# Input projection of a decoder layer: VectorE takes small attention steps ahead of weight splitting, and the last steps are placed unevenly

## The chip, the cores and the metric

One core of a Trainium2 chip runs the whole kernel. The metric is the time of one execution on the device in microseconds. The engines are TensorE (PE, with its weight loads shown as PEld), VectorE (DVE), ScalarE (ACT), GpSimd (POOL) and SyncE (SP). Each runs its own list of instructions in order; they wait for one another by semaphores. DMAs are issued by SP and POOL, a few by ACT.

## The reference, cut to what matters

One step of a one-layer decoder for 512 prompt rows and 32 sample rows (8 sequences of 4 tokens). Both pass through one input projection:

```python
z = jnp.einsum('btd,de->bte', x, w_in) + b_in
m_qk, m_v, m_o, m_i, m_f, n_q, c_k, c_v, s_k, s_v, w_k, w_v, n_g = split_columns(z)
```

The columns feed an mLSTM group (its q and k go through a causal convolution of width 4 and a SiLU) and a sparse attention group with three branches: compressed keys, 16 selected blocks of 64 keys, and a window of 512. For the sample rows, keys and values of the 2048 past positions lie in pages that a page table names:

```python
kv_past = cache_nsa_kv[page_table].reshape(dec_b, n_pages * PAGE_SIZE, 4, N_KV_HEADS, HEAD_DIM)
p_c = masked_softmax(s_c, dist_c >= 0, (-1,))
score = jnp.where(blk == cur, jnp.inf, jnp.where(blk < cur, imp, -jnp.inf))
top_s, top_i = lax.top_k(score, top_k)
```

The importance `imp` of a block is the sum of the compressed probabilities over it. Then follow the output projection, a layer norm, a gated FFN with its own convolution, and a second layer norm.

## The kernel before, in words

The input projection has 27 tiles of 128 output columns. A tile is eight k-steps of 128 input columns; in a k-step TensorE multiplies three times two halves of the rows (L1881, L1883), because each fp32 factor is split into a high and a low part: high times high, high times low, low times high. The high part of tile n's weights is a rounding copy by ScalarE (`split_hi`, L495), the low part a subtraction by VectorE (`split_lo`, L498) that waits for it. The high part of tile n + 2 waits until TensorE has used that of tile n. TensorE starts a tile when its low part is there and when the result of two tiles before has been taken out of PSUM: by VectorE (`rows_out`, L1166, tiles 1 to 10 and 23 to 26), by ScalarE into a convolution that VectorE does (`conv_rows`, then `rows_conv`, L1153 to L1160, then `silu`, tiles 11 to 18), or by ScalarE with a sigmoid (`sigmoid_rows`, L813, tiles 0 and 19 to 22).

The attention of the 32 sample rows is woven into this projection, for TensorE would else have no work that depends on the page stream. It is written as a list of small steps, `decode_halves`: a step (g, i, h) belongs to beat i of group g (four sequences each; i = -4 to -1 are the window, 0 to 15 the pages, four pages to a beat). While group g streams its pages, the previous group p = g - 1 goes through its softmaxes. The table `HALVES` (`halves_of_tiles`, L184) gives each tile its steps and each step its place k: TensorE does the step between k-step k and k + 1. The first 80 steps lie five to a tile in tiles 5 to 20, at k = 0, 2, 3, 5 and 7; the last 23, which have no more pages, lie four to a tile in tiles 21 to 26, at k = 0, 2, 4 and 6.

All engines read the same table, each from its own loop over the tiles. SP and POOL issue the DMAs of a step (pages L553, values L581) at tile n, SP then the weights of tile n + 4 (L614). ScalarE does the steps of tile n + 1 in turn n: after the high part of weights n + 2 the first of them, then sigmoid or convolution rows of tile n, then the second, SiLU, and the rest. VectorE does the steps of tile n in turn n, ahead of the low part of weights n + 2 and of the rows or convolution of tile n. That low part and these rows can't start before TensorE has finished tile n. Of the steps, those with work for VectorE are few: `past_scores` (L1275, L1278; adds a bias to the scores of 16 pages and frees a PSUM bank), `window_max` and `window_probs` (L1266), `compressed_max` and `compressed_probs` (L1243 to L1295), `select` (L1302 to L1315, the choice of blocks) and `selected_probs` (L1322), `out_rows` (L1326) and `to_mix` (L1332). Between them ScalarE does the exponentials (`selected_exp`, L873, is one) and the copies of transposed tiles (L826 keys, L868 importances, L881 probabilities). A bundle of TensorE's step (`next_bank`) takes one of two PSUM banks in turn and so waits for whoever empties it. TensorE's lines here: L1925 window keys, L1933 page keys, L1945 compression, L1956 scores, L1964 scores of the new keys, L1995 window probabilities, L1999 outputs, L2033 selected probabilities.

Of the kernel before, what the change touches and what calls it, by code (L numbers as in the profile page):

```python
# [34 lines left out]
ZT = 27  # L35
# [10 lines left out]
FIRST, TAIL = 5, 21  # L46
# [91 lines left out]
def decode_halves():  # L138

    for g in range(GROUPS + 1):  # L140
        for i in range(-SG, SG * QUADS):
            for h in range(2):
                if g < GROUPS or h == 1 or i == -SG:
                    yield g, i, h
    yield GROUPS + 1, -SG, 1
    yield GROUPS + 1, 1 - SG, 1
# [41 lines left out]
def halves_of_tiles():  # L188

    body = [x for x in decode_halves() if x[0] < GROUPS]  # L190
    tail = [x for x in decode_halves() if x[0] >= GROUPS]
    out = [[] for _ in range(ZT)]
    for n, x in enumerate(body):
        t = len(body) // (TAIL - FIRST)
        out[FIRST + n // t].append(((0, 2, 3, 5, 7)[n % t], x))
    for n, x in enumerate(tail):
        out[TAIL + n // 4].append(((0, 2, 4, 6)[n % 4], x))
    return out


HALVES = halves_of_tiles()


def layer(nc, a):
    with ExitStack() as ctx:
# [925 lines left out]
        def _(dve):  # L1131
# [232 lines left out]
                    to_mix(p - 1)  # L1364

            for n in range(ZT):
                for _, half in HALVES[n]:
                    decode_half(*half)
                if n == 4:
                    rows_out(n)  # L1370
                    sample_queries()
                if n + 2 < ZT:
                    split_lo(dve, n + 2)
                if n == Z_G:
                    dve.wait_ge(consts, NCONST)
                    gates_in()
                if (Z_NQ <= n < Z_MQ or n >= Z_MV) and n != 4:
                    rows_out(n)
                if Z_MQ <= n < Z_MQ + 8:
                    rows_conv(n - Z_MQ)  # L1380
                if n == 1:
                    gate_sums()
                if n == 2:
                    gate_maxima()
                    table_rows()
                if n == 3:
                    gate_columns()

            def token_columns(i):
                dve.wait_ge(tok_t, 3 * i + 1)  # L1390
# [231 lines left out]
            for c in range(2):  # L1622
                dve.wait_ge(sd_int, c + 1)
                out = inter.rearrange("p (t c) d -> p c t d", c=2)[:, c]
# [964 lines left out]
```

## Time and profile before

| | |
|---|---|
| time before, median of 3 runs | 925.68 us (924.83 to 926.03) |
| the profiled execution | 931.38 us |
| its span, first to last instruction | 929.4 us |
| mean granted TensorE clock | 0.938 |
| PE busy | 865.3 us (93%) |
| DVE busy | 594.2 us (64%) |
| ACT busy | 406.0 us (44%) |
| POOL busy | 134.6 us (14%) |

The input projection with the woven attention ends near 290 us of the span; the prompt's attention, the mLSTM, the output projection and the FFN follow. The profile is of one execution. Busy time of matmuls is modelled from pipelined instructions, so PE's 93% doesn't say that PE works at its peak; what shows are its waits and the clock that it was granted.

### The profile page before, as it was taken

The numbers are of one execution on the slowest core, as the hardware profiler recorded it, in microseconds if no ns is written. First come the engines' busy times: TensorE is split into PE (matmuls) and PEld (weight loads), VectorE is DVE, ScalarE is ACT, GpSimd is POOL, SyncE is SP. The second block draws the span as 40 slices with busy tenths as digits, with TensorE's granted clock in tenths as the row PEclk, the third lists the DMA queues.
The fourth block names the chain that finished last, engine by engine and source line by source line (L and its number), as shares of the span: only waits on it lengthen the run. The fifth ranks groups of instructions, "written<-read, shape, count | busy, mean of one in ns | idle before, by whom it ended". The sixth has DMA issues, their size and how long they took to land.

```text
span 929.4 us, 20070 instructions
## 1 busy us (share of the span) xinstructions
PE 865.3 (93%) x7843; PEld 784.5 (84%) x7843; DVE 594.2 (64%) x1227; ACT 406.0 (44%) x769; POOL 134.6 (14%) x248
## 2 busy tenths in 40 slices
PE   6999989898988899897889999999999999999994
PEld 6998878777877666665769999999999999999993
DVE  4622336541433687877887678888888888755556
ACT  4332345543523233477233355655555556222213
POOL 2022213253432200000010011111111111000000
PEclk9999989899989577999689999999999999999997
DMA  9267686677566000000214245222222222223212
GB/s 325 71 214 241 228 282 216 211 229 229 154 213 227 2 1 1 1 1 8 98 47 130 89 159 181 92 92 81 80 92 91 92 85 73 91 80 94 87 58 96
DMA packets 54888, 112.46 MB, mean 121 GB/s; under 512 B 7089, under 2 KB 32466, under 8 KB 54282
## 3 DMA queue, kind: packets, MB, share of 16 engines
q1 hardware_dynamic: 47074, 90.54, 29.7%
q0 software_dynamic: 6528, 17.83, 6.2%
q10 hardware_dynamic: 1192, 2.81, 0.8%
q8 instruction: 62, 1.02, 0.4%
q14 instruction: 32, 0.26, 0.1%
HBM read 105.54 MB, written 12.40 MB: 127 GB/s over the span
## 4 chain that ended last, share of the span: by engine, by line
PE 80%; DVE 10%; issue 4%; DMA 2%; ACT 2%; POOLq 2%; POOL 0%; ACTq 0%; SPq 0%; DVEq 0%
PE q L1883 32%; PE q L1881 29%; PE q L2204 2%; PE q L2220 2%; PE q L2230 2%; PE q L1945 1%; POOLq L517 1%; DVE xt L1428 1%; PE q L1933 1%; DMA arena<-in_pool 1%; PE q L2294 1%; DVE xt L1441 1%; PE q L1999 1%; PE q L1956 1%; PE q L2194 1%
## 5 line engine op out<-in xcount | busy, mean ns | idle before, releaser
L498 DVE TENSOR_TENSOR wring_r<-wring,whi_r 128x1024 fp32r<-128x1024 f32 (+1 forms) x101 | 120.2, 1191 | 162.3 <-ACT whi_r L495 162.0
L1881 PE MATMUL q<-arena_r,whi_r 128*128 128x256 f32 x712 | 212.4, 298 | 11.9 <-DVE wring_r L498 8.9
L1883 PE MATMUL q<-arena_r,whi_r 128*128 128x288 f32 (+1 forms) x712 | 214.1, 301 | 0.0
L1883 PE MATMUL q<-arena_r,wring_r 128*128 128x288 f32 (+1 forms) x712 | 213.7, 300 | 0.0
L1881 PE MATMUL q<-arena_r,wring_r 128*128 128x256 f32 x712 | 202.8, 285 | 0.0
L495 ACT ACTIVATE whi_r<-wring 128x1024 fp32r<-128x1024 f32 (+1 forms) x101 | 104.4, 1035 | 212.9 <-PE q L1883 212.5
L1883 PE MATMUL q<-xt_r,whi_r 128*128 128x290 f32 (+1 forms) x552 | 166.1, 301 | 0.0
L1881 PEld LDWEIGHTS q<-arena_r,whi_r 128*128 128x128 f32 x712 | 137.4, 193 | 23.4 <-DVE wring_r L498 8.9
L1881 PE MATMUL q<-xt_r,whi_r 128*128 128x256 f32 x552 | 157.0, 284 | 0.0
L1881 PEld LDWEIGHTS q<-arena_r,wring_r 128*128 128x128 f32 x712 | 137.5, 193 | 0.0
L1883 PEld LDWEIGHTS q<-arena_r,whi_r 128*128 128x128 f32 x712 | 137.5, 193 | 0.1
L1883 PEld LDWEIGHTS q<-arena_r,wring_r 128*128 128x128 f32 x712 | 137.2, 193 | 0.0
L1881 PEld LDWEIGHTS q<-xt_r,whi_r 128*128 128x128 f32 x552 | 106.4, 193 | 0.0
L1883 PEld LDWEIGHTS q<-xt_r,whi_r 128*128 128x128 f32 x552 | 106.1, 192 | 0.0
L987 ACT ACTIVATE whi<-q 128x128 f32<-128x128 f32 (+3 forms) x64 | 24.9, 436 | 67.3 <-PE q L2230 67.2
L553 POOL DMA_DIRECT2D arena<-in_pool x64 | 34.7, 542 | 132.3 <-PE q L1945 66.1
L826 ACT ACTIVATE mixt<-q 128x512 f32<-128x512 f32 x40 | 23.9, 598 | 68.0 <-PE q L1933 56.9
L1883 PE MATMUL q<-zt_r,whi_r 128*128 128x288 f32 x176 | 51.9, 297 | 0.0
L1881 PE MATMUL q<-zt_r,whi_r 128*128 128x256 f32 x176 | 49.0, 280 | 0.0
L763 POOL COPY smem<-zt 128x2 f32<-128x2 f32 x42 | 8.8, 211 | 247.1 <-ACT zt L1097 247.1
L581 POOL DMA_DIRECT2D arena<-in_pool x64 | 34.4, 537 | 53.8 <-issue 25.1
L1096 ACT ACTIVATE zt<-cst,sm 128x512 f32<-128x512 f32 x42 | 30.5, 727 | 26.5 <-DVE cst L1800 26.5
(458 smaller groups left out, 1564.0 us busy)
## 6 DMA issues: line engine op xcount, KB each, us to landing
wring<-in_w_up SPq DMA_DIRECT2D x42, 512.0 KB, 3.4
wring<-in_w_in SPq DMA_DIRECT2D x27, 512.0 KB, 5.0
arena<-in_pool SPq DMA_DIRECT2D x64, 192.0 KB, 3.5
arena<-in_pool POOLq DMA_DIRECT2D x64, 192.0 KB, 4.3
wring<-in_w_down SPq DMA_DIRECT2D x24, 448.0 KB, 3.2
arena<-in_pool SPq DMA_DIRECT2D x64, 64.0 KB, 2.2
arena<-in_pool POOLq DMA_DIRECT2D x64, 64.0 KB, 2.6
wring<-in_w_out SPq DMA_DIRECT2D x8, 512.0 KB, 7.1
```

Of the source, the lines that this page charges most:

```text
L495: return eng.activation(out, src, ACT.Copy)
L498: return eng.tensor_tensor(out, src, hi.bitcast(F32), ALU.subtract)
L553: eng.dma_start(pages[:, o % PAGE_RING, :], rows[k][:, 0:384]).then_inc(pg_land[o % PAGE_RING], 16)
L581: eng.dma_start(home[:, s, :], rows[s][:, 384:512]).then_inc(land, 16)
L826: act.activation(skt[i % SG], t, ACT.Copy).then_inc(nd_te, 1)
L987: act.activation(ptb[:, m % 2, g, 0:w], bank[4 + g][:, 0:w], ACT.Copy).then_inc(np_te, 1)
L1096: act.activation(u[:, 2:514], t[:, 0:T], ACT.Identity, bias=b, scale=-1.0)
L1881: pe.matmul(out[:, 0, 0:HALF], w, x[:, 0:HALF], start=(kk == 0 and n == 0), stop=(end and n == 2))
L1883: mm = pe.matmul(out[:, 1, 0:width - HALF], w, x[:, HALF:width], start=(kk == 0 and n == 0), stop=(end and n == 2))
L2204: return pe.matmul(bank[6][p, 128 * j:128 * j + 128], v, probs, start=start, stop=stop, skip_group_check=True)
L2220: mm = pe.matmul(bank[g][:, 0:w], q_of(GQ * g + j, i), zt[64 * g:64 * g + 64, (Z_SK, Z_WK)[k], 0:w], start=True, stop=True)
L2230: mm = pe.transpose(bank[4 + g][:, 128 * kk:128 * kk + 128], pb[:, m % 3, g, 128 * kk:128 * kk + 128], ident)
```

## The change

VectorE's loop does in turn n the steps of tile n + 1, as ScalarE does already: those at k = 0, 1 or 2 ahead of the low part of weights n + 2 and of the rows or convolution of tile n, the others behind these. And the last 23 steps are placed by a list of their own, 5, 4, 2, 5, 4 and 3 to a tile, for all engines.

```diff
-    for n, x in enumerate(tail):
-        out[TAIL + n // 4].append(((0, 2, 4, 6)[n % 4], x))
+    places = [(0, 1, 3, 5, 7), (0, 2, 4, 7), (4, 6), (0, 1, 3, 5, 7), (0, 2, 4, 6), (0, 2, 4)]
+    order = iter(tail)
+    for n, at in enumerate(places):
+        out[TAIL + n] = [(k, next(order)) for k in at]
     return out
...
             for n in range(ZT):
-                for _, half in HALVES[n]:
+                steps = HALVES[n + 1] if n + 1 < ZT else []
+                soon = [half for at, half in steps if at <= 2]
+                for half in soon:
                     decode_half(*half)
                 if n == 4:
                     rows_out(n)
...
                 if n == 3:
                     gate_columns()
+                for _, half in steps[len(soon):]:
+                    decode_half(*half)
```

In the tail the second group's steps move so: its `compressed_max` from tile 22, k = 0, to 21, k = 7; `compressed_probs` from 22, k = 4, to 22, k = 2; TensorE's importances from 22, k = 6, to 22, k = 4; `select` from 23, k = 0, to 22, k = 7; `selected_exp` from 23, k = 2, to 23, k = 4; `selected_probs` from 23, k = 4, to 23, k = 6; TensorE's first selected probabilities from 23, k = 6, to 24, k = 0. From tile 25 on the places are as before.

## Rows read from the trace of the kernel before

**Rows 1.** The page, part 4: the chain that ended last, shares by engine.
```profile
PE 80%; DVE 10%; issue 4%; DMA 2%; ACT 2%; POOLq 2%; POOL 0%; ACTq 0%; SPq 0%; DVEq 0%
```
**Rows 2.** PE's waits, 40 to 290 us: line and releaser, us in total, times, longest.
```profile
PE q L1964 <- DVE smem L1275: 4.3, 1, 4.3
PE q L2033 <- DVE smem L1322: 4.0, 1, 4.0
PE q L1925 <- DVE smem L1278: 3.4, 1, 3.4
PE q L1933 <- DMA arena<-in_pool: 2.6, 3, 1.5
PE q L1995 <- DVE arena L1266: 2.2, 1, 2.2
PE q L1999 <- DMA arena<-in_pool: 0.8, 1, 0.8
```
**Rows 3.** Stretches: length, busy of PE, PEld, DVE, ACT, POOL; PEclk; DMA share; GB/s.
```profile
128.80:135.70 6.90, 5.44 (x25) 5.44 (x26) 1.41 (x3) 1.50 (x9) 0.55 (x1) 0.51 0.91 373
...
166.40:173.20 6.80, 4.78 (x24) 4.45 (x28) 1.90 (x8) 3.65 (x5) 0.00 (x0) 0.50 0.34 129
...
197.10:200.50 3.40, 3.40 (x34) 3.07 (x37) 0.00 (x0) 0.39 (x1) 2.00 (x4) 0.50 0.64 204
200.50:227.80 27.30, 24.59 (x373) 19.72 (x364) 6.59 (x10) 11.83 (x22) 10.91 (x21) 1.00 0.76 231
227.80:234.70 6.90, 6.48 (x55) 5.35 (x59) 0.79 (x1) 2.46 (x3) 1.68 (x4) 0.51 0.63 160
...
258.50:265.40 6.90, 5.82 (x36) 5.15 (x37) 4.27 (x10) 1.77 (x4) 0.28 (x1) 0.51 0.52 198
```
**Rows 4.** VectorE in order of time: start, us, instruction, idle before and its releaser.
```profile
123.52 1.23 DVE L498 TENSOR_TENSOR wring_r<-wring,whi_r 128x1024 fp32r<-128x1024 f32 x1 [4.44 <-ACT whi_r L495]
...
129.39 0.61 DVE L1275 TENSOR_SCALAR smem<-q,arena 128x384 f32<-128x384 f32 x1
129.92 0.28 DVE L1278 TENSOR_TENSOR smem<-q,arena 128x128 f32<-128x128 f32 x1
...
163.30 0.19 DVE L1302 MAX8 dsc<-zt 128x8 f32<-128x32 f32 x1
...
167.62 0.75 DVE L1275 TENSOR_SCALAR smem<-q,arena 128x512 f32<-128x512 f32 x1
```
**Rows 5.** TensorE in order of time: the scores that `past_scores` reads.
```profile
123.01 1.07 PE L1956 MATMUL q<-mixt,arena 128*32 128x512 f32 x8
...
160.90 1.06 PE L1956 MATMUL q<-mixt,arena 128*32 128x512 f32 x8
```
**Rows 6.** ScalarE in order of time: its copy of the first group's importances.
```profile
155.46 0.20 ACT L868 ACTIVATE zt<-q 128x32 f32<-128x32 f32 x1 [2.00 <-PE q L2020]
```
**Rows 7.** A stretch of bare projection in tile 23, columns as in rows 3.
```profile
250.80:255.50 4.70, 4.70 (x40) 4.52 (x36) 4.33 (x16) 3.53 (x5) 2.15 (x4) 1.00 0.48 141
```
**Rows 8.** GpSimd in order of time: a pair of page loads.
```profile
162.08 1.15 POOL L553 DMA_DIRECT2D arena<-in_pool  x2 [1.07 <-issue]
```
**Rows 9.** DMA issues, 158 to 170 us: count, KB each, median us to landing.
```profile
arena<-in_pool POOLq DMA_DIRECT2D x4, 192.0 KB, 5.8
```
**Rows 10.** GpSimd's longest wait, 182 to 230 us, columns as in rows 2.
```profile
POOL arena L581 <- issue: 10.2, 5, 2.3
```
**Rows 11.** ScalarE in order of time, tiles 22 and 23.
```profile
249.01 0.20 ACT L868 ACTIVATE zt<-q 128x32 f32<-128x32 f32 x1 [3.50 <-PE q L2020]
...
249.83 1.06 ACT L495 ACTIVATE whi_r<-wring 128x1024 fp32r<-128x1024 f32 x1 [0.46 <-PE q L1883]
250.91 1.28 ACT L813 ACT_TABLE_LOAD   x1
252.21 0.69 ACT L813 ACTIVATE zt<-q,col 128x512 f32<-128x512 f32 x1
...
256.49 2.03 ACT L873 ACTIVATE smem<-smem,sm 128x2080 f32<-128x2080 f32 x1 [2.12 <-DVE sm L1315]
```

## The prediction

> **What bounds the kernel now.** I read the chain of work that ended last first: 80% of it is TensorE (PE), so time is saved only where PE stands still or runs slowly [rows 1]. The change touches the input projection alone, so the second view is PE's list of waits from 40 to 290 us. It has six entries: four waits for VectorE (4.3, 4.0, 3.4 and 2.2 us, 13.9 together) and four short ones for DMAs under two lines (2.6 and 0.8 us) [rows 2]. No wait is for weights. The third view is the granted clock. Behind each wait for VectorE lies a stretch at 1.2 GHz, half of the full 2.4, and a fifth lies behind the DMA waits; elsewhere the projection runs at full clock [rows 3]. PE's work takes double time there, so half of its busy time is lost: 5.44/2 = 2.7 us behind the wait of 3.4, 4.78/2 = 2.4 behind that of 4.3, 3.40/2 = 1.7 behind that of 2.2, 5.82/2 = 2.9 behind that of 4.0, and 6.48/2 = 3.2 behind the DMA waits. The four sites thus cost
>
> - A, tile 13, page keys behind `past_scores` (L1278): 3.4 + 2.7 = 6.1
> - B, tile 16, `new_scores` behind `past_scores` (L1275): 4.3 + 2.4 = 6.7
> - C, tile 18, window probabilities (L1266): 2.2 + 1.7 = 3.9
> - D, tile 23, selected probabilities (L1322): 4.0 + 2.9 = 6.9
>
> 23.6 us in all. That is the most the change can give by its own mechanism.
>
> The fourth view, VectorE's order of time, says why PE waits. At A, VectorE stood idle for 4.4 us until 123.5, did the low part of weights, then the convolution; `past_scores` ran at 129.4 with no idle time ahead of it [rows 4], although PE had issued the scores it reads at 123.0 and finished 1.1 us later [rows 5]. It waited for its place in VectorE's order and for nothing else. At B `select` starts at 163.3, again straight behind the convolution, and `past_scores` at 167.6 straight behind it [rows 4]; what `select` reads was there from 155.7 (ScalarE's copy, 155.46 + 0.20 [rows 6]) and the scores from 162.0 (160.90 + 1.06 [rows 5]).
>
> **The change, part by part.** No instruction is added to or removed from VectorE; the sample attention's steps keep their order among themselves. VectorE now does the steps of tile n+1 during its turn n, those placed at k <= 2 ahead of the low part of weights n+2 and of the rows or convolution of tile n. For the steps at k > 2 nothing changes against those, since they already came behind the rows of tile n. SP and GpSimd go by the same table, but the tail steps that issue DMAs (the values of the sample attention) stay in tiles 21, 22 and 24, in the same order, so no transfer is moved past a weight load: no cost.
>
> *Price of the early place.* Low parts and rows may now wait for a step's input. Six steps wait for work of the tile in hand (tiles 8, 13, 15, 16, 21 and 22). The deadline is PE's start of the next tile. One k-step takes 4.70/6 = 0.78 us of PE (36 weight loads, six per k-step), a bare tile 6.3 [rows 7], so a step at k = 2 leaves five k-steps, 3.9 us and the tile's other steps, for a low part of 1.2 us [rows 4]. In A the low part ends at 124.1 + 0.9 + 1.2 = 126.2, when the convolution could start before. Tightest is tile 22 (at D): 1.0 us or more to spare. I take 0; bounds 0 and 1.2 for each of the six.
>
> *A.* `past_scores` runs at 124.1 to 125.0, before PE asks at 126.8 (130.2, when `past_scores` ended [rows 4], less the wait of 3.4). The convolution waits for ScalarE anyway. Gain 6.1; bounds 0 and 6.1.
>
> *B.* `select` runs from 155.7 to 160.0, `past_scores` from 162.0 to 162.8, and PE asks at 164.1 (167.62 + 0.75 [rows 4], less 4.3). The wait goes, and the next one appears: 2.0 us later (two k-steps and the small products) PE turns the pages of the next beat, at 166.1. Half of these are issued by GpSimd from 162.08, the second of the pair at about 162.7, and its pages take 5.8 us to land in this stretch: 168.5 [rows 8, 9]. So PE waits 2.4 us for a DMA, hidden until now by its longer wait. The nearest row is C's: 2.2 us of waiting were followed by 3.4 us of half clock that cost 1.7; I take that here too. Gain 6.7 - 2.4 - 1.7 = 2.6; bounds 0 (all goes into the DMA) and 6.7.
>
> *C.* The probabilities need only ScalarE's exponentials and now come ahead of low part and convolution; the wait goes. But from 182 to 230 us GpSimd's idle time ahead of value loads is mostly issue, 10.2 us in five cases, not PE [rows 10]: it issues as fast as it can, and the DMA waits of the second view are PE's for the pages at the end of that stretch. PE comes 3.9 us sooner to the same late pages and waits there longer. I take 0; bounds 0 and 3.9.
>
> *D, with the new places of the tail*, in the profile's own times, as if A to C had not moved. `select` moves from k = 0 of tile 23 to the end of tile 22, the probabilities to k = 6 of 23, PE's first use to k = 0 of 24. ScalarE copies the importances at 249.01 [rows 11], seven k-steps into tile 22; now it is five, 1.6 us sooner: 247.6 with its 0.2. PE never waited for the probabilities behind them [rows 2]; it now asks 1.6 us sooner, and they come 0.9 sooner, because their exponentials no longer stand behind sigmoid rows (0.69 and a short second part [rows 11]): at most 0.7 late, and I take nothing. PE asks for them at about 246.9, so they are there by 247.6 at the latest, and the low part of weights 23, now behind them, by 248.8: 1.0 us or more before tile 22 ends (249.8, when ScalarE splits the next weights [rows 11]). `select` takes 4.3 (163.30 to 167.62 [rows 4]): done at 251.9. ScalarE has split weights by 250.9, loads its table to 252.2, and its exponentials (2.03 and 0.2) end at 254.4; VectorE's probabilities follow at once, and PE asks at about 257. So the wait goes. What is late next is ScalarE: these exponentials now stand ahead of the sigmoid rows of tile 22, and PE may not start tile 24 before those: 254.4 + table load 1.28 + 0.9 = 256.6, against PE's 249.8 + 0.4 of products + 6.3 = 256.5 [rows 7, 11]; with the semaphores some 0.5 of a wait. Gain 6.9 - 0.5 = 6.4; bounds 0.3 and 6.9.
>
> On the table load, the row has 1.28 us, and the sigmoid starts 0.02 us behind it [rows 11]. The Trainium skill ("ScalarE: Activation LUTs", What ACT_TABLE_LOAD costs) adds a drain of about 1.38 us to each switch. By the row the sum above stands. By the page two switches' drains, 2.8 us, would fall ahead of tile 24, and D's gain would be near 3.6, the sum near 12.3. The trace shows no such gap, so I stay with the row.
>
> **Sum.** 6.1 + 2.6 + 0 + 6.4 = 15.1 us. The profiled execution took 931.38 us (span 929.4); with the change 916.3. The timed runs' median is 925.68, 5.7 below the profiled one, so 925.7 - 15.1 = 910.6. Behind the projection the order of work is unchanged, and I take that it simply begins sooner.
>
> **The rivals.**
>
> 1. *All four sites go and the pages keep up* (the pages of B land earlier, GpSimd has slack without a profiler): 925.7 - 23.6 = 902; with half of C, 904. For: the timed runs are already 5.7 faster than the profiled one. Against: GpSimd's issue-bound stretch. Chance 0.13.
> 2. *D comes back at tile 24*: ScalarE, behind `select` and two table switches, is some 3 us late with the sigmoid rows, and the clock falls again (3.4). D gives 6.9 - 3.0 - 3.4 = 0.5, in all 9.2: 916.5. For: only 0.1 us lies between the two times above. Against: every term is from rows. Chance 0.14.
> 3. *The page stream paces PE and the clock goes with it.* With C's wait gone PE meets several waits of about 1 us for pages from 200 to 228. If these held the clock at 1.2 GHz through that stretch, its 24.6 us of PE work [rows 3] would cost up to 24.6 more; at half of that stretch, 12.3, less the 3.9 of slack that C gives: -8.4, in all 6.7: 919. For: the DMA waits of 222 to 228 were followed by 6.9 us of half clock. Against: at half clock PE stops waiting. Chance 0.11.
> 4. *Slower: the low parts come too late.* Place: the six tiles whose early step awaits work in hand. It decides when such a step's input comes over 1.0 us later than worked out above (tile 22), or over 2.7 us (the others: 3.9 less the low part). Price: the low part's 1.2 us and a stretch of half clock, 3.4, in each: 6 x 4.6 = 27.6 against 15.1, so 938. For: VectorE idles up to 4.4 us ahead of low parts, so it does work close to ScalarE's heels [rows 4]. Against: PE has not one wait for low parts in these tiles today. Chance 0.07.
> 5. *The change doesn't do what it says*: the moved steps wait for their inputs as long as before. Against: both `past_scores` and `select` ran without idle time ahead of them. 925.7, chance 0.05.
>
> **How the numbers follow.** The forecast, 12 to 18 us of gain, has 0.50; with rivals 1, 2 and 3 that makes faster 0.88, the same 0.05 (rival 5), slower 0.07 (rival 4). Within 0.2% (1.9 us) a measurement of this kernel can't be told from no change. The range must leave out at most 0.2: from 904 (most of rival 1 is inside) to 920 (rivals 2 and 3 are inside).
>
> **What would show each step right or wrong.** Right: PE's list of waits from 40 to 290 us no longer has L1278, L1275, L1266 and L1322 of VectorE, or has them under 1 us; half-clock stretches at tiles 13 and 23 are gone; the wait for pages (L1933) has grown, by about 2.4 at tile 16 and by 3 to 4 from tile 19 on; at tile 24 PE waits under 1 us for ScalarE. VectorE's `past_scores` of A starts within 1 us of PE's scores. The projection ends near 274 us in place of 289. Wrong: PE waits for weights' low parts (L498) at the head of a tile, or for sigmoid rows over 2 us, or the time saved by 290 us is lost again in the prompt's attention.

## The result, and the profile after

The changed kernel takes 918.8 us (916.52 to 921.19, 5 runs) against 925.63 us (924.72 to 926.03, 5 runs) before: a ratio of 0.9931, interval 0.9907 to 0.9954. It is faster, by 6.8 us (0.7%, and the interval leaves out 1); 15.1 had been forecast.

The shares of the chain that ended last, to set beside [rows 1]: PE has 77% in place of 80, DMAs and SP's queue have 4 and 2 in place of 2 and 0.

```profile
PE 77%; DVE 9%; issue 4%; DMA 4%; SPq 2%; ACT 1%; POOLq 1%; POOL 0%; ACTq 0%; DVEq 0%
```

PE's waits from 40 to 290 us, as in [rows 2]. All four waits for VectorE are gone, and no wait for a low part (L500) has come. What stands there is DMA: pages (L1939) 8.7 us in place of 2.6, values (L2005) 4.5 in place of 0.8. (The third line lies behind the projection.) The wait for sigmoid rows at L1887 is 0.2 us; the forecast had 0.5.

```profile
PE q L1939 <- DMA arena<-in_pool: 8.7, 9, 2.0
PE q L2005 <- DMA arena<-in_pool: 4.5, 3, 3.0
PE q L2226 <- DVE zt L1170: 1.2, 1, 1.2
PE q L1887 <- ACT zt L817: 0.2, 1, 0.2
```

The stretches that answer to [rows 3]: site A in tile 13, site B in tile 16, the end of the page stream, and tile 24. At A TensorE now works all 9 us at full clock. Half clock is left behind the pages of tile 16, at the end of the page stream, and behind a wait in tile 24.

```profile
116.00:125.00 9.00, 9.00 (x126) 7.50 (x125) 3.82 (x8) 2.25 (x3) 2.88 (x4) 1.00 0.92 284
162.40:169.30 6.90, 5.76 (x51) 4.97 (x52) 3.22 (x11) 1.16 (x3) 1.08 (x2) 0.51 0.49 148
220.40:227.30 6.90, 5.96 (x53) 5.20 (x52) 0.00 (x0) 1.59 (x2) 1.07 (x2) 0.51 0.70 182
250.00:257.00 7.00, 4.27 (x44) 3.66 (x42) 2.14 (x3) 1.24 (x2) 2.15 (x4) 1.00 0.75 271
257.90:264.80 6.90, 6.57 (x68) 5.72 (x72) 0.00 (x0) 0.60 (x1) 2.67 (x5) 0.75 0.74 249
```

VectorE in order of time at A, which answers to the head of [rows 4]: `past_scores` (its second instruction is now L1280) comes ahead of the low part (L500) and of the convolution (L1155), and waits for PE's scores alone.

```profile
124.49 0.62 DVE L1277 TENSOR_SCALAR smem<-q,arena 128x384 f32<-128x384 f32 x1 [5.08 <-PE q L1962]
125.03 0.28 DVE L1280 TENSOR_TENSOR smem<-q,arena 128x128 f32<-128x128 f32 x1
125.22 1.22 DVE L500 TENSOR_TENSOR wring_r<-wring,whi_r 128x1024 fp32r<-128x1024 f32 x1
126.55 0.58 DVE L1155 TENSOR_SCALAR mixt<-mixt,col 128x568 f32<-128x568 f32 x1
```

**Where each site's gain went.** ScalarE's split of weights (L497, before L495) starts once per tile, in nearly every tile just when TensorE sets the buffer free, so its start is a mark. Item n is the weights of tile n, and item n + 2 is split when tile n is done: tile 13 lies between the marks of items 14 and 15. The table gives how far the marks' lead over the one profiled execution of the kernel before grew over each site, in us. The 2nd and 3rd profile are those of e15_change_again and e18_change_beside below.

| site (marks) | forecast | profile | 2nd | 3rd |
|---|---|---|---|---|
| A (items 14 to 15) | 6.1 | 6.0 | 6.0 | 6.0 |
| B (17 to 18) | 2.6 | 1.1 | 3.3 | 4.7 |
| C (18 to 23) | 0 | 0.1 | 2.7 | 2.7 |
| D (23 to 26) | 6.4 | 0.3 | -1.1 | 1.2 |
| lead at item 26 | | 7.2 | 10.7 | 13.5 |
| lead at the last item | 15.1 | 10.2 | 12.6 | 13.5 |

B differs because both its page waits and the clock behind them do: waits of 3.1, 1.9 and 1.5 us in tile 16, with about 6.9, 3.4 and 0 us at half clock. The first profile's stretch is shown above (0.51); the same 162.40 to 169.30 us in the 2nd and the 3rd have

```profile
162.40:169.30 6.90, 6.55 (x92) 6.08 (x93) 4.45 (x12) 2.86 (x7) 1.08 (x2) 0.75 0.69 191
162.40:169.30 6.90, 6.49 (x102) 5.78 (x103) 5.11 (x14) 4.00 (x8) 2.00 (x4) 1.00 0.76 234
```

A came out each time, and D never. D was first won (5.7 us from item 24 to 25 in all three profiles) and then lost from item 25 to 26: 5.4, 6.8 and 4.5 us. PE in order of time in tile 24, in the first profile, shows where: the outputs of the selected blocks stand twice before values that have not landed.

```profile
252.87 0.64 PE L2005 MATMUL q<-arena,cst 128*32 128x128 f32 x16 [0.95 <-DMA arena<-in_pool]
258.23 1.08 PE L2005 MATMUL q<-arena,cst 128*32 128x128 f32 x16 [3.01 <-DMA arena<-in_pool]
```

**What is late, and why.** SP's queue in order of time, the eight loads that hold the values c0 and c2 (c numbers a group's blocks of values, four loads each, one per sequence; SP issues the even ones, GpSimd the odd ones); first before, then after:

```profile
250.03 5.95 SPq L581 DMA_DIRECT2D arena<-in_pool  x8
```

```profile
243.82 7.05 SPq L583 DMA_DIRECT2D arena<-in_pool  x8
```

And ScalarE in order of time, its exponentials of the selected blocks and the DMA that it issues behind them; first before, then after:

```profile
256.49 2.03 ACT L873 ACTIVATE smem<-smem,sm 128x2080 f32<-128x2080 f32 x1 [2.12 <-DVE sm L1315]
256.50 0.75 ACTq L944 DMA_DIRECT2D relrow<-relone  x1
```

```profile
245.34 2.04 ACT L875 ACTIVATE smem<-smem,sm 128x2080 f32<-128x2080 f32 x1
245.36 0.75 ACTq L946 DMA_DIRECT2D relrow<-relone  x1
```

That DMA copies the bias table of the prompt's attention within DRAM, one row per head into 128 (2.62 MB). Before, the exponentials waited for VectorE's `select`, and the copy, next in ScalarE's order, left at 256.50, when SP's eight loads (250.03 to 255.98) were all issued. Now it leaves at 245.36, in the middle of them, and its packets run from 247.0 to 266.1. From last issue to landing c0 took 3.04 us before and 6.44 after, c2 1.82 and 7.56.

### The profile page after: what moved, and what is told of

The parts are those of the page before. It is cut to its first block, busy times and chain, and to the rows that moved or that the text cites. A ratio compares the mean times of both kernels' runs of the same rounds, so it can differ in the third digit from the quotient of the medians.

```text
span 919.2 us, 20072 instructions
## 1 busy us (share of the span) xinstructions
PE 854.8 (93%) x7843; PEld 774.7 (84%) x7843; DVE 594.1 (65%) x1227; ACT 407.3 (44%) x771; POOL 134.6 (15%) x248
## 4 chain that ended last, share of the span: by engine, by line
PE 77%; DVE 9%; issue 4%; DMA 4%; SPq 2%; ACT 1%; POOLq 1%; POOL 0%; ACTq 0%; DVEq 0%
PE q L1889 31%; PE q L1887 29%; DMA arena<-in_pool 4%; PE q L2226 2%; PE q L2210 2%; PE q L1951 2%; DVE xt L1434 2%; PE q L2236 1%; PE q L1939 1%; POOLq L519 1%; SPq L583 1%; DVE xt L1447 1%; PE q L2200 1%; SPq L519 1%; PE q L2300 1%
## 5 line engine op out<-in xcount | busy, mean ns | idle before, releaser
L1887 PE MATMUL q<-arena_r,whi_r 128*128 128x256 f32 x712 | 211.3, 297 | 12.2 <-DVE wring_r L500 9.0
L1887 PE MATMUL q<-arena_r,wring_r 128*128 128x256 f32 x712 | 201.5, 283 | 0.0
L497 ACT ACTIVATE whi_r<-wring 128x1024 fp32r<-128x1024 f32 (+1 forms) x101 | 104.3, 1034 | 215.2 <-PE q L1889 214.6
L500 DVE TENSOR_TENSOR wring_r<-wring,whi_r 128x1024 fp32r<-128x1024 f32 (+1 forms) x101 | 120.1, 1190 | 119.8 <-ACT whi_r L497 119.5
L1887 PE MATMUL q<-xt_r,whi_r 128*128 128x256 f32 x552 | 156.2, 283 | 0.0
L1887 PEld LDWEIGHTS q<-arena_r,whi_r 128*128 128x128 f32 x712 | 136.2, 191 | 23.5 <-DVE wring_r L500 9.0
L1887 PEld LDWEIGHTS q<-arena_r,wring_r 128*128 128x128 f32 x712 | 136.1, 191 | 0.0
L1889 PEld LDWEIGHTS q<-arena_r,wring_r 128*128 128x128 f32 x712 | 135.8, 191 | 0.0
L1887 PEld LDWEIGHTS q<-xt_r,whi_r 128*128 128x128 f32 x552 | 105.7, 191 | 0.0
L989 ACT ACTIVATE whi<-q 128x128 f32<-128x128 f32 (+3 forms) x64 | 24.5, 435 | 62.8 <-PE q L2236 62.8
L1887 PE MATMUL q<-zt_r,whi_r 128*128 128x256 f32 x176 | 49.0, 280 | 0.0
```

The lines of the kernel that those rows point to most:

```text
L497: return eng.activation(out, src, ACT.Copy)
L500: return eng.tensor_tensor(out, src, hi.bitcast(F32), ALU.subtract)
L989: act.activation(ptb[:, m % 2, g, 0:w], bank[4 + g][:, 0:w], ACT.Copy).then_inc(np_te, 1)
L1887: pe.matmul(out[:, 0, 0:HALF], w, x[:, 0:HALF], start=(kk == 0 and n == 0), stop=(end and n == 2))
L1889: mm = pe.matmul(out[:, 1, 0:width - HALF], w, x[:, HALF:width], start=(kk == 0 and n == 0), stop=(end and n == 2))
```

## The experiments

Theory: the copy, let go 11 us sooner by the wait that went, slows the values and takes D's gain; the page stream, paced by the engines that issue it, takes what B and C win. Rivals: the values are issued too late; the bytes pace the pages; the new places of the last steps, not VectorE's order, do what was seen. "Lead" below is that of ScalarE's mark over the kernel before. Runs of one paragraph shared a chip unless said; the median before was 924.1 to 926.8 us on the five chips. The diffs are against the changed kernel.

**The two parts alone.** `e1_order` has VectorE's new order with the old places of the last steps; `e2_places` the new places with VectorE's old order.

```diff
 # e1_order
-    places = [(0, 1, 3, 5, 7), (0, 2, 4, 7), (4, 6), ...]
-    for n, at in enumerate(places):
-        out[TAIL + n] = [(k, next(order)) for k in at]
+    for n, x in enumerate(tail):
+        out[TAIL + n // 4].append(((0, 2, 4, 6)[n % 4], x))
 # e2_places
-                steps = HALVES[n + 1] if n + 1 < ZT else []
-                soon = [half for at, half in steps if at <= 2]
-                for half in soon:
+                for _, half in HALVES[n]:
...
```

> VectorE's new order alone, with the tail's old places. Theory: the waits of tiles 13, 16 and 18 go as in the changed kernel (5.7 and 1.1 us kept by tiles 14 and 17, nothing from tile 18), and tile 23 keeps its wait for selected probabilities of about 4 us. As the new places gave back in tile 24 all they had won, this kernel should be as fast as the changed one: 919 us, ratio to before 0.993. Rival (the tail's places carry a part of the gain): 921 to 924, nearer to before.

> The tail's new places alone, with VectorE's old order. Theory: the wait of tile 23 (4.0 us) and its half clock go, but the values of the second group come late at tile 24, because ScalarE issues the 2.6 MB table copy (L944) sooner, ahead of them: waits for DMAs at L1999 of 3 to 4 us in tile 24; ratio to before 0.998 to 1.001. Rival (D is worth 6.4 us as forecast, and the loss in tile 24 comes only because PE arrives earlier from tiles 13 to 18): 919 us, 0.993.

Measured: e1_order 917.28 us, ratio 0.9893 (0.9849 to 0.9938); e2_places 928.48 us, 1.0008 (0.9976 to 1.0039). The order alone gives the whole gain, the places alone nothing. PE's waits in e2_places, 40 to 290 us: those for VectorE at B, A and C (the last 2.2 us at L1997) stayed, and the values cost 5.4.

```profile
PE q L2001 <- DMA arena<-in_pool: 5.4, 4, 3.0
PE q L1966 <- DVE smem L1277: 4.3, 1, 4.3
PE q L1927 <- DVE smem L1280: 3.3, 1, 3.3
```

D was won and lost there as in the change: 5.7 us of lead at tile 23, lost again at tile 24, though PE came no earlier from tiles 13 to 18. That was the theory of e2_places, and its rival is out. PE's waits in e1_order, 40 to 290 us: VectorE's selected probabilities cost 1.9 us in place of 4.0, and the values 6.7, one wait of 4.8 among them.

```profile
PE q L2003 <- DMA arena<-in_pool: 6.7, 4, 4.8
PE q L1937 <- DMA arena<-in_pool: 6.6, 10, 1.1
PE q L2037 <- DVE smem L1322: 1.9, 1, 1.9
```

Its copy left at 240.6, and c2 took 8.22 us; in e2_places the copy left at 249.5, and c0 and c2 took 7.39 and 7.78. So either part alone brings the collision, since either lets `selected_exp`, and with it the copy, go early against the values. The places turn VectorE's 1.9 us (about 4 had been expected) into none, and cost some at the head of the prompt's attention: PE waits 1.1 us for VectorE there in the kernel before and in every run with the old places, 2.5 in every run with the new ones.

**The copy moved.** `e3_copy_later` issues it one tile later, `e4_copy_early` in tile 6 (63.8 us); both shared the chip of the two above. `e5_copy_lull` puts it in tile 20, behind the page stream, and `e6_no_copy` leaves it out (the prompt's attention then has an unshifted bias); these two ran on a second chip.

```diff
-                if n == TAIL + 1:
+                if n == TAIL + 2:      # e3_copy_later; 6 in e4_copy_early; TAIL - 1 in e5_copy_lull
                     act.wait_ge(rel_out, 16)
                     act.dma_start(relrow.ap(), relone.ap()...)
 # e6_no_copy: these three lines go, and
-            sp.wait_ge(rel_out, 32)
+            sp.wait_ge(rel_out, 16)
-                return bass.AP(tensor=relrow, offset=127 + first, ap=[[NREL - 1, 128], [128 * NREL, H], [1, n]])
+                return bass.AP(tensor=relone, offset=first, ap=[[0, 128], [NREL, H], [1, n]])
```

> The changed kernel with the table copy (DRAM to DRAM, 2.6 MB) issued by ScalarE one turn later, behind the values for blocks 0 to 3. Theory (the copy holds up the values): the waits at L2005 in tile 24, 0.95 and 3.0 us, fall under 1 us together, the half clock behind them goes, and the time is 4 to 6 us below the changed kernel: 913 to 915. Rival (SP issues these values too late for PE's earlier arrival, with or without the copy): the same waits, 918 to 919. A second loss is possible at the end: SP reads the table behind the projection and may wait for the copy.

> The changed kernel with the table copy issued at turn 6, near 55 us, when the page stream begins. Theory: as in the run with the later copy the waits at L2005 in tile 24 go, 4 to 6 us, and page waits in tiles 6 to 9 cost 0 to 3 us: 913 to 917. Rival (values late for SP's own order): the waits in tile 24 stay, 918 to 922.

> ScalarE's table copy (2.62 MB within DRAM) is put two tiles earlier, to about 230 us, where the page stream has ended and the DMA share of the changed kernel is 0.39. Theory (the copy held up the values that tile 24 reads): values c0 and c2 land 2 to 3.5 us after their last issue instead of 6.44 and 7.56, TensorE's waits for values at 252.87 (0.95) and 258.23 (3.01) and the half clock after them are gone, ScalarE's high part of item 26 stands 11 to 13 us earlier than in the kernel before instead of 7.2, and the span shrinks by a further 3 to 5 us (values c4 to c9, read later, may take some us more at no cost). Rival (the values are late because SyncE issues them too late in the new order, whatever the copy does): c0 and c2 stay over 5 us, the two waits stay over 2.5 us together, item 26 stays at 7 to 8.

> The changed kernel without ScalarE's table copy: the 128 shifted rows are not written, and the attention's table is loaded from the one unshifted row for every partition (so the bias of the prompt's attention is left unshifted). Theory: with nothing to collide with, values c0 to c15 all land within 4.5 us of their last issue, the waits for values in tiles 24 and 25 are gone, item 26 stands 12 to 13.5 us ahead of the kernel before (forecast of the sum: 15.1 less what the two page streams took). This is the whole of what the copy costs the change at tiles 24 and 25: 5 us. Rival: waits for values stay over 2.5 us because the loads themselves are issued too late.

Measured:

| | us | ratio | lead at items 25, 26 | what waits |
|---|---|---|---|---|
| e3_copy_later | 917.63 | 0.9899 (0.9863 to 0.9934) | 16.5, 16.7 | values c10 to c14 (9.4 to 10.8 us to land): 1.28 and 3.05 us in tile 25 |
| e4_copy_early | 918.08 | 0.9917 (0.9889 to 0.9946) | 11.3, 11.4 | pages of tiles 7 to 10; 6.3 us lost by item 14; no value late in tiles 24 and 25 |
| e5_copy_lull | 915.07 | 0.9906 (0.9871 to 0.9942) | 14.9, 14.3 | TensorE in tile 24, 2.2 us, for ScalarE, which waits for item 25's weights |
| e6_no_copy | 911.63 | 0.9854 (0.9819 to 0.9889) | 17.9, 18.0 | no value after tile 22 |

The loss goes with the copy wherever it stands, and what waits is whatever loads beside it. So the two waits in tile 24 went in e3_copy_later and e4_copy_early, as their theory said, and their times (913 to 915 and 913 to 917 expected) were missed all the same. The forecast of e5_copy_lull missed it too: the two waits for values went, but c0 still took 7.87 us, and the copy now held up a load of weights. ScalarE in order of time in e5_copy_lull:

```profile
247.24 1.06 ACT L497 ACTIVATE whi_r<-wring 128x1024 fp32r<-128x1024 f32 x1 [2.84 <-DMA wring<-in_w_in]
```

DMA issues from 238 to 262 us (count, KB each, median us from issue to landing), first the changed kernel, then e6_no_copy: without the copy the loads on SP's queue take half the time, those on GpSimd's 2.3 us in place of 3.3.

```profile
arena<-in_pool SPq DMA_DIRECT2D x20, 64.0 KB, 4.3
arena<-in_pool POOLq DMA_DIRECT2D x16, 64.0 KB, 3.3
wring<-in_w_in SPq DMA_DIRECT2D x2, 512.0 KB, 6.9
```

```profile
arena<-in_pool SPq DMA_DIRECT2D x20, 64.0 KB, 2.1
arena<-in_pool POOLq DMA_DIRECT2D x17, 64.0 KB, 2.3
wring<-in_w_in SPq DMA_DIRECT2D x1, 512.0 KB, 3.3
```

In e4_copy_early, too, D holds: 5.5 us of lead at item 23, 11.4 at 26; its gain is spent on the pages ahead. In e3_copy_later the lead of 16.7 at item 26 is down to 12.3 at item 27, behind tile 25's waits. In e6_no_copy D gives 5.9 us (12.1 of lead at item 23, 18.0 at 26; 12 to 13.5 had been expected at 26).

**The page stream.** In `e7_fixed_pages` GpSimd's page and value loads take fixed pages, so that no page numbers are loaded into its registers (half of the samples' attention reads wrong pages); it shared the chip of e5 and e6. `e16_fixed_sp`, on another chip, does the same for SyncE's loads alone.

```diff
         def page_rows(eng, first, step, n):
+            if eng == mybir.EngineType.Pool:      # .SP in e16_fixed_sp
+                return [a["pool"][(first + step * k) % POOL_PAGES] for k in range(n)]
```

> The changed kernel, where GpSimd's page and value loads take fixed pages instead of pages read from the table (no page numbers are loaded into its registers; the same bytes, the same queue and the same order). The attention of the samples then reads wrong pages for half of its blocks. Theory (the gains of tiles 16 and 18 were given back to the page stream because GpSimd's issue of it, register loads between the loads, is what paces the pages): GpSimd saves about 2 us a pair of loads, so the page waits at 162.45 and 164.23 (3.1 together) and at tiles 19 and 20 (4.8 from 199 to 222) shrink to under 3 us together, and item 23 stands 9 to 13 us ahead of the kernel before instead of 6.9. Rival (the bytes pace it: DMA share 0.63 to 0.85 there): the page waits stay within 1.5 us of their 8, and item 23 stays at 6 to 8.

> The changed kernel, where SyncE's page and value loads, and not GpSimd's, take fixed pages (half of the samples' attention reads wrong pages). SyncE's turns in the value stretch take 6.5 us as GpSimd's do, so either could be the one that paces the pages. If GpSimd alone paces them, the page waits stay at 6 us or more and item 23 stands 7 to 12 us ahead of the kernel before, as in the changed kernel with the copy elsewhere; if both do, half or more of them goes and item 23 stands 14 to 17.5 us ahead, near the 17.75 of the run with GpSimd's pages fixed. The wait for values at tile 24 stays in either case, since the copy is in its place.

Measured: e7_fixed_pages 911.77 us, 0.9858 (0.9823 to 0.9892); e16_fixed_sp 909.35 us, 0.9806 (0.9776 to 0.9837). GpSimd in order of time, in the changed kernel: 1.97 us of issue ahead of each four values and 1.08 ahead of a pair of pages. In it stand the load of the page numbers from the table and the register work behind it.

```profile
185.04 2.33 POOL L583 DMA_DIRECT2D arena<-in_pool  x4 [1.97 <-issue]
188.45 1.15 POOL L555 DMA_DIRECT2D arena<-in_pool  x2 [1.08 <-issue]
191.57 2.33 POOL L583 DMA_DIRECT2D arena<-in_pool  x4 [1.97 <-issue]
194.98 1.15 POOL L555 DMA_DIRECT2D arena<-in_pool  x2 [1.08 <-PE q L1951]
```

The same stretch in e7_fixed_pages: a turn takes 4.6 us instead of 6.5, and its idle time is waiting for PE.

```profile
184.44 1.07 POOL L557 DMA_DIRECT2D arena<-in_pool  x2 [0.61 <-PE q L1953]
186.72 2.12 POOL L585 DMA_DIRECT2D arena<-in_pool  x4 [1.21 <-PE q L2007]
189.08 1.07 POOL L557 DMA_DIRECT2D arena<-in_pool  x2 [0.23 <-PE q L1953]
191.48 2.12 POOL L585 DMA_DIRECT2D arena<-in_pool  x4 [1.33 <-PE q L2007]
```

There the page waits at tile 16 are gone (none over 0.2 us), B gives 6.7 us (all of it), and the lead at item 23 is 17.8, more than the 9 to 13 expected. The loads themselves land no faster (192 KB on GpSimd's queue: 4.4 us in the median against 4.5), so it is their issue that came sooner. That the bytes pace the pages falls: from 150 to 220 us this kernel moved 251 GB/s at a DMA share of 0.81, the changed one 225 at 0.75. The two stretches:

```profile
150.00:220.00 70.00, 66.53 (x942) 54.63 (x940) 30.82 (x68) 38.63 (x67) 28.69 (x55) 0.98 0.81 251
```

```profile
150.00:220.00 70.00, 62.32 (x865) 50.14 (x863) 29.10 (x66) 34.27 (x61) 27.81 (x52) 0.95 0.75 225
```

e16_fixed_sp has 13.6 of lead at item 23, between the two bounds that were set for it. It had lost 2.2 us by item 15 that the change beside it (e15_change_again) had not; from there to item 23 it wins 10.0, the change 6.0, e7_fixed_pages 11.5. So freeing either engine gives most of it: both pace the stream. Its last sentence was wrong, and usefully so: values c0 and c2, issued by a faster SyncE from 231.27 on, were in flight before the copy left at 238.61, landed in 2.3 and 2.1 us, and tile 24 had no wait for values.

**Both causes away.** `e11_fixed_no_copy` is e6_no_copy with GpSimd's fixed pages, on a further chip.

> Both named losses taken away at once: GpSimd's loads take fixed pages (no page numbers loaded into registers; half of the samples' attention reads wrong pages), and the table copy is left out (the bias of the prompt's attention is left unshifted). Theory (the four waits removed from VectorE are worth 6.1, 6.7, 3.9 and 6.9 us, 23.6 together, and only these two causes took some of it back): item 26 stands 22 to 24.5 us ahead of the kernel before, no wait for values or pages over 2.5 us is left after tile 16, and the ratio is 0.978 to 0.983. Rival (something else limits the projection, such as TensorE's clock or the weights' loads): item 26 stays at 18 to 20 as with either cause alone.

Measured: 905.13 us, 0.9773 (0.974 to 0.9806); lead at item 26 24.75. The sites' rows give 6.0 (A), 6.7 (B), 5.3 (C) and 5.9 (D). PE's waits, 40 to 270 us: 3.2 us of DMA are left.

```profile
PE q L2004 <- DMA arena<-in_pool: 2.3, 2, 1.9
...
PE q L1938 <- DMA arena<-in_pool: 0.9, 1, 0.9
PE q L1886 <- ACT zt L819: 0.2, 1, 0.2
```

The lead and the ratio came out a little beyond the theory's 24.5 us and 0.978, and no wait is over 2.5 us. So these two causes are what took B's and D's gain back, and the rival is out. That all 23.6 us were there to be had is not shown: C's row, 5.3 against 3.9 priced, also counts half clock that was the profiled execution's own (see C below), the medians are 20.6 us apart, and the kernel before was not run with both causes away.

**The copy in parts.** `e9_pieces` issues it as eight heads in tiles 6 to 13, `e10_pieces_order` the same with the old places; both ran beside e11. `e12_small_packets`, there too, keeps its place but moves five strips, in pieces of 512 bytes in place of 2560. `e13_two_halves` splits it between tiles 5 and 20, and `e14_pieces_again` and `e15_change_again` repeat the pieces and the change itself; these three ran beside e16_fixed_sp.

```diff
 # e9_pieces
-                if n == TAIL + 1:
+                if 6 <= n < 6 + H:
                     act.wait_ge(rel_out, 16)
-                    act.dma_start(relrow.ap(), relone.ap().unsqueeze(1).broadcast_to([H, 128, NREL]))...
+                    act.dma_start(relrow.ap()[n - 6], relone.ap()[n - 6:n - 5, :].broadcast_to([128, NREL]))...
 # e12_small_packets
+                    for c in range(0, NREL, 128):
+                        act.dma_start(relrow.ap()[:, :, c:c + 128], ...)
 # e13_two_halves
+                if n in (5, TAIL - 1):      # heads 0 to 3, then 4 to 7
```

> The changed kernel with the table copy cut into its eight heads (0.33 MB each), one issued per tile in tiles 6 to 13, instead of all of it in tile 22. Theory (any transfer beside a large copy is slowed, so small pieces where the pages still have slack cost little): the values of tiles 24 and 25 land within 4.5 us of their last issue and their waits are gone; the early cost is 0 to 3 us instead of the 6.25 us of the whole copy at tile 6 (page waits at tiles 9 to 12); item 26 stands 15 to 18 us ahead of the kernel before, and this is the fastest version with full results, 910 to 914 us on the first chip's scale, ratio 0.983 to 0.988. Rival (the page stream has no slack in tiles 6 to 13 either): the early cost is again 5 us or more, and the time is that of the copy at tile 6 (ratio 0.9917).

> The new order on VectorE with the old places of the last steps, and the copy in eight pieces in tiles 6 to 13. Theory: as the run in pieces with the new places, but one wait for VectorE's selected probabilities (1.9 us) stays at tile 24, as it did in both earlier runs with the old places; the ratio stands 0 to 0.003 above that run's. If the new places are worth more than that, the ratio is 0.005 or more above; if nothing, the two agree within 0.001 and the wait is given back elsewhere.

> The changed kernel with the copy in its place (tile 22) and of the same bytes, but moved as five column strips, so that its pieces are 512 bytes long instead of 2560. Theory that the values (512 bytes a piece) are held up because the DMA engines take turns between the queues piece by piece: with pieces five times shorter the values c0 and c2 land within 4.5 us of their last issue instead of 6.44 and 7.56, the two waits in tile 24 shrink to under 1.5 us together, and the copy itself takes longer. Rival (they share bytes, or the DRAM): c0 and c2 still take over 5.5 us and the waits stay over 2.5 us together.

> The changed kernel with the table copy cut in two: heads 0 to 3 (1.3 MB) at tile 5, before the page stream is at its full pace, heads 4 to 7 at tile 20, in the lull behind it. Theory: neither half has the time to hold up what the whole did: values c0 and c2 land within 4.5 us of their last issue, item 25's weights are not late, the early cost by tile 13 is under 2.5 us (6.25 for the whole copy at tile 6, 2.2 for the eight pieces), item 26 stands 16 to 18 us ahead of the kernel before, and the ratio is 0.983 to 0.988, level with or below the eight pieces on this chip. Rival: the half in the lull still reaches the values of tile 24 (c0 over 5 us, a wait of over 1 us), and the ratio is 0.988 to 0.992.

> The eight pieces again, to stand beside the change itself on one chip: ratio 0.984 to 0.990 and below the change's by 0.004 or more; the early cost by tile 13 is 1.5 to 3 us, and no wait for values stands at tile 24.

> The changed kernel itself again, with a second profile. Theory of the copy: values c0 and c2 again take over 5.5 us and tile 24 again loses 4 to 6 us to them, ratio 0.990 to 0.995. Of tile 16 two accounts are open: if the 1.1 us gained there is its lasting worth, item 18 stands again 6.5 to 7.5 us ahead of the kernel before; if the half clock behind the two page waits was that one execution's own, item 18 stands 8.5 to 9.5 us ahead (2.6 to 3.2 gained) and TensorE keeps its full clock there.

| | us | ratio | lead at 13, 26 | c0, c2 to land |
|---|---|---|---|---|
| e9_pieces | 914.09 | 0.9878 (0.984 to 0.9917) | -2.2, 16.1 | 2.23, 1.83 |
| e10_pieces_order | 917.23 | 0.9902 (0.9864 to 0.9939) | -1.5, 14.0 | 3.15, 1.74 |
| e12_small_packets | 923.98 | 0.9982 (0.9955 to 1.0009) | -0.3, 4.3 | 4.38, 6.09 |
| e13_two_halves | 919.78 | 0.992 (0.9898 to 0.9942) | -3.8, 14.4 | 5.11, 1.83 |
| e14_pieces_again | 918.42 | 0.9909 (0.9873 to 0.9945) | -4.5, 12.3 | 3.39, 1.84 |
| e15_change_again | 918.81 | 0.9922 (0.9887 to 0.9956) | -0.3, 10.7 | 6.83, 7.64 |

The pieces keep the values on time at tile 24, as expected, but pages pay for them early: 2.2 us in one profile, 4.5 in the next, where 1.5 to 3 had been expected. Beside the change on one chip they gain 0.0013 in place of 0.004 or more, which the runs can't tell from nothing, and two halves gain nothing, as their rival had it. In e15_change_again tile 24 lost 6.8 us, more than expected; item 18 stands 9.05 us ahead, in the range set for a full clock at tile 16, though half clock was there for about 3.4 us (above). So the theory of the copy stands in the traces, while moving or cutting it mostly moves the loss. e10_pieces_order kept its 1.9 us for VectorE, as expected; its distance to e9_pieces, 0.0024, is within the intervals.

e12_small_packets answers another question than it was built for. c0 took 4.38 us, as the theory said, c2 6.09, as the rival said, so neither reading of the sharing is shown. What it cost came from ScalarE, which stood still while it issued the strips. ScalarE in order of time in e12_small_packets (ACTq is its queue):

```profile
243.05 4.29 ACTq L947 DMA_DIRECT2D relrow<-relone  x1
...
247.37 8.51 ACTq L947 DMA_DIRECT2D relrow<-relone  x2
255.98 1.06 ACT L497 ACTIVATE whi_r<-wring 128x1024 fp32r<-128x1024 f32 x1 [11.08 <-issue]
```

**Old places with the copy in the lull.** `e8_order_lull` (beside e5 to e7) joins e1_order with the copy at tile 20; `e17_order_lull_again` repeats it beside the change, `e18_change_beside`, on one chip.

> The new order on VectorE with the old places of the last steps, and the table copy at tile 20 as in the run with the copy in the lull. With the old places the values c0 and c2 took 6.22 and 8.22 us and one wait of 4.8 us stood at 253.57; theory: both go, as does the half clock, item 26 stands 14 to 16 us ahead of the kernel before instead of 11.2, and the span is at or below that of the copy in the lull with the new places. Rival (with the old places VectorE's selected probabilities or the issue of the values are late anyway): a wait of 2 us or more stays before tile 25.

> The new order on VectorE with the old places of the last steps and the copy in the lull at tile 20, again, to stand beside the change on one chip. If it beats the change, its ratio is below the change's by 0.004 or more (0.9869 against 0.9931 and 0.9922 so far, on three chips); if the copy's place and the places of the last steps only move losses about, the two agree within 0.002.

> The changed kernel itself, beside the run before on the same chip: ratio 0.990 to 0.995; in its profile values c0 and c2 again take over 5.5 us from last issue to landing, tile 24 loses 4 to 6 us to them, and item 18 stands 6.5 to 9.5 us ahead of the kernel before.

Measured: e8_order_lull 912.46 us, 0.9869 (0.9834 to 0.9904); e17_order_lull_again 913.25 us, 0.9849 (0.9809 to 0.9889); e18_change_beside 917.99 us, 0.9902 (0.9863 to 0.9941). The mean of the two is 0.9859, that of the change's three 0.9918: the best version with full results so far. On the one chip they shared the two intervals against the kernel before overlap, but the runs themselves hardly do: 912.07 to 916.21 us in five runs, 914.29 to 920.02 in six of the change. The lead at item 26, 13.5 and 13.0, missed the 14 to 16 expected: 1.9 us for VectorE in tile 23 and 1.4 for values in tile 24 stay, much as the rival said, and c0 still took 8.86 and 7.76 us. Part of what it wins beyond the change lies behind the projection: its last mark stands 19.3 and 15.1 us ahead; PE's wait for VectorE at the head of the prompt's attention (L2175 in the change) is 1.1 us there, 2.5 in the change, which goes with the places.

In e18_change_beside c0 took 3.29 us, less than expected, and c2 7.91; tile 24 lost 4.5 us all the same.

## Why the prediction was wrong

- *The direction and the mechanism of A* held: 6.0 us in each of three profiles against 6.1. The price of the early place, taken as 0, was 0: PE has no wait for L500 in any of them. Rivals 4 and 5 are out.
- *B* was forecast at 2.6 with bounds 0 and 6.7. The three profiles have 1.1, 3.3 and 4.7, their mean near the forecast. The wait that replaces it is the one named, for pages issued by GpSimd; its length (3.1, 1.9 and 1.5 us against 2.4 forecast) and the half clock behind it (about 6.9, 3.4 and 0 us against 3.4) change from one execution to the next. With GpSimd freed B is worth 6.7.
- *C* was forecast at 0; 0.1, 2.7 and 2.7 came. The 3.9 us are won at tile 18 each time and spent on pages in tiles 19 and 20. It is the issue that paces them, as the step had it, though on SyncE as much as on GpSimd. That a part is kept is not shown: the row also spans tile 20, where the profiled execution of the kernel before had its half clock behind DMA waits (227.80 to 234.70 [rows 3]). e2_places is a second trace of VectorE's old order; it has its page waits there too, but full clock, and its own row for C is 3.6 us. From 226 to 238 us it has:

```profile
226.00:238.00 12.00, 11.20 (x118) 9.18 (x117) 2.53 (x6) 5.89 (x16) 3.22 (x6) 1.00 0.87 265
```

Against that execution the change gains nothing over these tiles, so the forecast of 0 stands better than the table makes it look.
- *D is the step that failed*: 6.4 us forecast, 0.3, -1.1 and 1.2 found. Its size was nearly right (5.9 once the copy is out), and so was ScalarE's timing (0.2 us of wait for the sigmoid rows against 0.5). Wrong was the sentence "the tail steps that issue DMAs (the values of the sample attention) stay in tiles 21, 22 and 24, in the same order, so no transfer is moved past a weight load: no cost". It went through SP's and GpSimd's queues and left out ScalarE's, where the table copy stood right behind the exponentials that the wait had held up. The row was there to be read: ScalarE's queue at 256.50 in the trace before. What the runs showed in its place: the copy, issued at 245.36, takes the last loads of c0 and c2 to 6.44 and 7.56 us and costs tile 24 4.5 to 6.8 us; with the copy away, or out of these values' way, D is 5.8 to 5.9 (e6_no_copy, e3_copy_later, e4_copy_early, e9_pieces, e16_fixed_sp). Tile 24 is where rival 2 looked for the loss, and its 0.5 for D is near what came, but by another cause. That rival 3's 919 us lies nearest to the 918.8 is luck too: it needs half clock through half of a page stretch of 27.3 us, and in the three profiles of the change half clock in tiles 19 to 21 lasts about 6.9, 3.4 and 3.4 us.
- *The sum against the median.* The forecast took 15.1 us, worked out from an execution of 931.38 us, off a median of 925.68. In the profiles the change's lead at the last mark is 10.2, 12.6 and 13.5 us, in the medians 6.8, 7.9 and 8.3 (918.8, 918.81 and 917.99 against 925.63, 926.73 and 926.33). 80 later runs of the kernel before have a median of 926.3 at a mean granted clock of 0.947; the profiled one had 0.938. So some of its half clock was that execution's own. The one other trace of the old order, e2_places, shows which: A, B and C have half clock again (about 3.4, 6.8 and 3.4 us, A thus 0.9 us cheaper), the stretch at tile 20 has not. The sum did not price that stretch, but every lead over the profiled execution counts it. For D there is no second trace.
- *Behind the projection* the forecast had everything simply begin sooner. From item 26 to the last one the lead changed by 3.0, 1.9 and -0.1 us. Of this only the longer wait at the head of the prompt's attention (2.5 us in place of 1.1) is traced, to the new places; the rest was not tried.
- *The table load.* On D the Trainium skill ("ScalarE: Activation LUTs", What ACT_TABLE_LOAD costs) would have added 1.38 us of drain to each switch; the trace after stands against it again (a load of 1.28 us from 247.49, its sigmoid from 248.78, and 0.2 us of wait for sigmoid rows), and the step that failed is not this one.
- A rule that would have warned of it is in the Trainium skill ("DMA: Bandwidth & Descriptors", Queues, rings and completion order): each DMA engine takes turns between the queues that have work, a packet at a time. The trace agrees so far that queues get in each other's way: 64 KB loads on SP's queue took a median of 4.3 us beside the copy on ScalarE's queue and 2.1 without it. The turns themselves no run here shows; e12_small_packets did not settle them.

## What to carry to other kernels

When a wait is removed, list everything that stands behind the waiting instruction on *its own* engine and on the engines it lets go, DMAs first: a wait can be what kept a large transfer out of the way of small urgent ones. Before pricing four waits at their full cost, look at what feeds the stage next (here page and value loads whose issue took about 6.5 us a turn on each of two engines), since a faster stage is paid only up to that pace. And price a sum from an execution as fast as the median, or take its excess off first.

## What was not expected of the hardware

- A copy of 2.62 MB within DRAM, issued by one engine in 0.75 us, slowed small loads on other queues while it lasted (64 KB, median: 2.1 to 4.3 us on SP's queue, 2.3 to 3.3 on GpSimd's; 11.07 us for the last of one set of four), and weight loads (512 KB: 6.9 us for two beside it, 3.3 for one without).
- Cut to pieces of 512 bytes, the same copy stopped the engine that issued it: ScalarE stood 11.08 us, two issues taking 8.51 us together, where the whole copy in pieces of 2560 bytes took 0.75.
- Fetching four page numbers into registers, with the register work behind it, costs GpSimd 1.97 us ahead of 2.33 us of issue, nearly half of the two together; with fixed pages the four loads take 2.12, and what stands ahead of them is a wait for TensorE.
